# Rotary work between the first units, and a state-space stretch with triangle sums and two result banks

### What does this kernel compute?

```
ang = pos * inv; cos, sin = cos(ang), sin(ang)            # rotary, first block
dt = softplus(dt_raw + dt_bias); a = -exp(a_log)
xdt = x * dt;  adt = dt * a;  a_cs = cumsum(adt)          # per chunk of 128 tokens
decay[i, j] = exp(a_cs[i] - a_cs[j]) for j <= i, else 0
cb = cm @ bm.T
y_diag = (cb * decay) @ xdt
states = bm.T @ (xdt * exp(a_cs[-1] - a_cs))
y_off = (cm @ prev_state) * exp(a_cs)                     # second chunk only
y = (y_diag + y_off + x * d_skip) * silu(z); grouped RMS norm
ya = rmsnorm(gelu(u) * (tril(w_s) @ layernorm(gelu(v)) + b_s))
h = h + concat(ya, yb) @ w_out
```

### What does the change do?

- The rotary angles on VectorE, one block ahead of the first mix, are split: the angles follow the mix of unit 1, the two range reductions follow the mixes of units 2 and 4. The fills of two buffers move ahead of the first norm.
- The projection of the step sizes uses high and low weights side by side: one matmul of 32 columns in place of two of 16, and VectorE adds the two halves.
- The gated branch's transposes, with their copies on ScalarE and subtractions on VectorE, move from ahead of convolution unit 5 to behind it.
- The exponents of the decay are made on TensorE alone: GpSimd multiplies the steps by a strict triangle, and their product with the other triangle gives a_cs[i] - a_cs[j] for j <= i and 0 elsewhere. VectorE's subtractions and minima go, and ScalarE takes the exponential from PSUM in two halves.
- The off-diagonal products of the second chunk are made ahead of the four rounds, in the two banks of the states, and added to y there. The rounds write y to these two banks in turn.

```diff
-        w_dt_hi = sb("w_dt_hi", [P, KD, 16], F32R, m2)
-        w_dt_lo = sb("w_dt_lo", [P, KD, 16], F32R, m2)
+        w_dt_both = sb("w_dt_both", [P, KD, 2, 16], F32R, m2)
+        w_dt_hi, w_dt_lo = w_dt_both[:, :, 0, :], w_dt_both[:, :, 1, :]
...
+        after = sb("after", [P, P], F32, m2)
+        steps_in = [v[:, m, :].rearrange("p (h n) -> p h n", h=8) for v in (vg_rm, u_rm) for m in range(NHALF)]
...
+            for n in range(4):
+                m, g = divmod(n, 2)
+                if n == 0:
+                    pool.wait_ge(S("dt_adt"), AGAIN["dt_adt"][1] + 1)
+                    link(pool.tensor_scalar(after[:, :], consts[:, KIND["tri"], :], -1.0, 1.0, ALU.mult, ALU.add))
+                    pool.wait_ge(S("gm_y"), AGAIN["gm_y"][1] + 1)
+                if n == 2:
+                    pool.wait_ge(S("gm_tr"), 4)
+                pool.tensor_tensor(steps_in[n], after[:, :].unsqueeze(1).to_broadcast([P, 8, P]),
+                                   dt_s[:, 6, m, 8 * g:8 * g + 8].unsqueeze(2).to_broadcast([P, 8, P]),
+                                   ALU.mult).then_inc(S("ssm_steps"), 1)
...
-                    for n, (x, w) in enumerate(((x_hi, w_dt_hi), (x_hi, w_dt_lo), (x_lo, w_dt_hi))):
-                        mm = pe.matmul(pb[0][:, 16 * m:16 * m + 16], x[:, k, m * P:(m + 1) * P], w[:, k, :],
-                                       start=(k == 0 and n == 0), stop=(k == KD - 1 and n == 2))
+                    both = (pb[0][:, 32 * m:32 * m + 32], x_hi, w_dt_both[:, k, :, :].rearrange("p h n -> p (h n)"))
+                    low = (pb[0][:, 32 * m:32 * m + 16], x_lo, w_dt_hi[:, k, :])
+                    for n, (dst, x, w) in enumerate((low, both) if k else (both, low)):
+                        mm = pe.matmul(dst, x[:, k, m * P:(m + 1) * P], w, start=(k == 0 and n == 0),
+                                       stop=(k == KD - 1 and n == 1))
...
-                if j == 5:
-                    pe.wait_ge(S("gm_y"), AGAIN["gm_y"][1] + 1)
-                    turn_normed(u_rm, "gm_tr")
                 unit_t(FIRST["xbc"] + j, None, 8, x_hi, x_lo, (4 + j % 4,))
+            pe.wait_ge(S("gm_y"), AGAIN["gm_y"][1] + 1)
+            turn_normed(u_rm, "gm_tr")
...
             def decay_rows(n):
-                m, g = divmod(n, 2)
+                pe.wait_ge(S("ssm_steps"), n + 1)
                 for i in range(8):
-                    mm = pe.matmul(pb[i // 4][:, i % 4 * P:(i % 4 + 1) * P],
-                                   dt_s[:, 6, m, 8 * g + i:8 * g + i + 1].to_broadcast([P, P]),
+                    mm = pe.matmul(pb[i // 4][:, i % 4 * P:(i % 4 + 1) * P], steps_in[n][:, i, :],
                                    consts[:, KIND["tri"], :], start=True, stop=True)
                 mm.then_inc(S("ssm_row"), 1)
...
             decay_rows(0)
             fill_2("row")
             pe.wait_ge(S("ssm_stc"), AGAIN["ssm_stc"][1] + 2)
+            for g in range(2):
+                mm = pe.matmul(pb[2 + g][:, :], xbc_f[:, 10 + g, P:T], sstate[:, g, :], start=True, stop=True)
+            mm.then_inc(S("ssm_off"), 1)
             for n in range(4):
                 m, g = divmod(n, 2)
                 if n < 3:
-                    pe.wait_ge(S("ssm_diff"), AGAIN["ssm_diff"][1] + 2 * n + 2)
+                    pe.wait_ge(S("ssm_exp"), AGAIN["ssm_exp"][1] + 2 * n + 2)
                     decay_rows(n + 1)
-                if n:
-                    pe.wait_ge(S("ssm_yadd"), n)
-                if m:
-                    pe.matmul(pb[3][:, :], xbc_f[:, 10 + g, P:T], sstate[:, g, :], start=True,
-                              stop=True).then_inc(S("ssm_off"), 1)
                 fill_2(f"a{n}")
+                if n < 2:
+                    pe.wait_ge(S("ssm_offd"), n + 1)
+                else:
+                    pe.wait_ge(S("ssm_yadd"), n - 1)
                 pe.wait_ge(S("ssm_att"), AGAIN["ssm_att"][1] + n + 1)
                 for i in range(8):
                     h = 8 * g + i
-                    mm = pe.matmul(pb[2][:, i * 64:i * 64 + 64], att[n % 2][:, i, :], xd_rm[:, m, h * 64:h * 64 + 64],
+                    mm = pe.matmul(pb[2 + n % 2][:, i * 64:i * 64 + 64], att[n % 2][:, i, :], xd_rm[:, m, h * 64:h * 64 + 64],
                                    start=True, stop=True)
                 mm.then_inc(S("ssm_y"), 1)
...
-            act.wait_ge(S("ret_trig"), 1)
+            act.wait_ge(S("ret_trig"), 2)
...
-                if j == 5:
-                    turned_hi(0, "gm_tr", (0, 1, 2, 3), "gm_out", y2_hi, "gm_hi")
...
+            turned_hi(0, "gm_tr", (0, 1, 2, 3), "gm_out", y2_hi, "gm_hi")
...
-            behind_2("a0")
             for n in range(4):
-                act.wait_ge(S("ssm_min"), AGAIN["ssm_min"][1] + n + 1)
-                act.activation(att[n % 2][:, :, :], att[n % 2][:, :, :], ACT.Exp).then_inc(S("ssm_exp"), 1)
-                if n:
-                    behind_2(f"a{n}")
+                act.wait_ge(S("ssm_row"), AGAIN["ssm_row"][1] + n + 1)
+                if n >= 2:
+                    act.wait_ge(S("ssm_y"), n - 1)
+                for b in range(2):
+                    act.activation(att[n % 2][:, 4 * b:4 * b + 4, :], bank(b, 4), ACT.Exp).then_inc(S("ssm_exp"), 1)
+                behind_2(f"a{n}")
...
+            link(dve.memset(cmask[:, :, :], 1.0))
+            dve.memset(cmask[:, :, :].rearrange("p a (c n) -> p (a c) n", n=CHUNK)[:, :, 0:1], 0.0)
+            dve.memset(psh_flat[:, :].rearrange("p (g n) -> p g n", g=4)[:, :, 0:1], 0.0).then_inc(S("rw_init"), 1)
             norm(0, "mix_pre", lambda m: None)
             dve.wait_ge(S("first_hi"), 1)
...
+            def angles():
+                dve.wait_ge(S("trig_small"), 32)
+                link(dve.tensor_copy(posf[:, 0, :], posi[:, :]))
+                for m in range(NHALF):
+                    ins = dve.tensor_scalar(trig[:, 0, m, :], inv, posf[:, 0, m:m + 1], None, ALU.mult)
+                link(ins)
+            def reduced(i, quarter):
                 turns, rest = trig[:, 1, :, :], trig[:, 2 + i, :, :]
                 link(dve.tensor_scalar(turns, trig[:, 0, :, :], 1.0 / TWO_PI, quarter, ALU.mult, ALU.add))
                 link(dve.tensor_scalar(turns, turns, ROUND, None, ALU.add))
...
                     link(dve.scalar_tensor_tensor(out=rest, in0=turns, scalar=-part, in1=src, op0=ALU.mult, op1=ALU.add))
                     src = rest
                 link(dve.tensor_scalar(rest, rest, quarter * TWO_PI, PI_F32, ALU.add, ALU.min))
-                ins = dve.tensor_scalar(rest, rest, -PI_F32, None, ALU.max)
-                link(ins)
-            dve.tensor_scalar(trig[:, 0, :, :], trig[:, 0, :, :], 0.0, None, ALU.add).then_inc(S("ret_trig"), 1)
-            link(dve.memset(cmask[:, :, :], 1.0))
-            dve.memset(cmask[:, :, :].rearrange("p a (c n) -> p (a c) n", n=CHUNK)[:, :, 0:1], 0.0)
-            dve.memset(psh_flat[:, :].rearrange("p (g n) -> p g n", g=4)[:, :, 0:1], 0.0).then_inc(S("rw_init"), 1)
+                dve.tensor_scalar(rest, rest, -PI_F32, None, ALU.max).then_inc(S("ret_trig"), 1)
             def shift_mix(j, it):
...
                 for i in range(2):
                     dve.scalar_tensor_tensor(out=pm[:, 2 * j + i, :], in0=act_w[:, i, :], scalar=col("mu", 2 * j + i),
                                              in1=now[:, i, :], op0=ALU.mult, op1=ALU.add).then_inc(S("rw_pm"), 1)
+                if j == 1:
+                    angles()
+                elif j in (2, 4):
+                    reduced(j // 2 - 1, (j // 2 - 1) / 4)
...
-            link(dve.tensor_tensor(dt_s[:, 0, :, :], pb[0][:, 0:32].rearrange("p (m h) -> p m h", m=2), bias, ALU.add))
+            link(dve.tensor_reduce(dt_s[:, 0, :, :], pb[0][:, 0:64].rearrange("p (m two h) -> p m h two", m=2, two=2),
+                                   AX_X, ALU.add))
+            link(dve.tensor_tensor(dt_s[:, 0, :, :], dt_s[:, 0, :, :], bias, ALU.add))
...
-                if j == 5:
-                    turned_lo(0, "gm_hi", (0, 1, 2, 3), "gm_out", y2_hi, y2_lo, "gm_lo")
...
+            turned_lo(0, "gm_hi", (0, 1, 2, 3), "gm_out", y2_hi, y2_lo, "gm_lo")
...
-            def decays(n):
-                m, g = divmod(n, 2)
-                a = att[n % 2]
-                dve.wait_ge(S("ssm_row"), AGAIN["ssm_row"][1] + n + 1)
-                if n >= 2:
-                    dve.wait_ge(S("ssm_y"), n - 1)
-                for b in range(2):
-                    h = 8 * g + 4 * b
-                    dve.tensor_tensor(a[:, 4 * b:4 * b + 4, :], bank(b, 4),
-                                      dt_s[:, 7, m, h:h + 4].unsqueeze(2).to_broadcast([P, 4, P]),
-                                      ALU.subtract).then_inc(S("ssm_diff"), 1)
-                dve.wait_ge(S("ssm_diff"), AGAIN["ssm_diff"][1] + 2 * n + 2)
-                dve.tensor_scalar(a[:, :, :], a[:, :, :], 0.0, None, ALU.min).then_inc(S("ssm_min"), 1)
-            decays(0)
```

(35 more changed lines are left out.)

### What does the profiler show before the change?

The page is one execution under the profiler, slowest core; times in us unless marked ns, Lnnn a source line. Parts: engine busy times, 40 slices in busy tenths (PEclk is TensorE's granted clock), DMA queues, the critical chain, the costliest instruction groups (busy, mean ns, idle before and its releaser), DMA issues.

```text
span 1121.7 us, 19406 instructions
## 1 busy us (share of the span) xinstructions
PE 1087.1 (97%) x8044; PEld 962.1 (86%) x8044; DVE 742.4 (66%) x894; ACT 541.6 (48%) x589; POOL 182.0 (16%) x148
## 2 busy tenths in 40 slices
PE   7999999999999999999999999999999999999996
PEld 6978888989899999888888888889887888888875
DVE  6768655668677687456767645578875676765464
ACT  4474323533466666336544434534742465453352
POOL 1000270000011211001333300140000023322000
PEclk9999999999999999999999999999998999999999
DMA  8534233435445555554555555644432565555550
GB/s 283 171 119 151 77 110 107 152 123 201 171 155 182 185 187 188 188 181 158 187 187 187 188 188 188 209 150 151 150 113 77 186 197 187 187 188 188 191 185 37
DMA packets 125296, 185.29 MB, mean 165 GB/s; under 512 B 3185, under 2 KB 96673, under 8 KB 125233
## 3 DMA queue, kind: packets, MB, share of 16 engines
q1 hardware_dynamic: 123264, 177.73, 47.4%
q0 software_dynamic: 1968, 6.65, 1.8%
HBM read 183.31 MB, written 1.05 MB: 164 GB/s over the span
## 4 chain that ended last, share of the span: by engine, by line
PE 82%; DVE 11%; ACT 3%; issue 3%; DMA 0%; POOL 0%; SPq 0%; DVEq 0%; POOLq 0%; ACTq 0%
PE bank L612 27%; PE bank L599 22%; PE bank L572 17%; PE bank L664 5%; DVE w_lo L1615 4%; PE bank L849 2%; ACT w_hi L1245 1%; PE bank L703 1%; DVE xbc_f L2189 1%; PE bank L1195 1%; DVE x_both L1662 1%; PE bank L1093 1%; DVE x_both L1682 1%; PE bank L766 1%; PE bank L1172 0%
## 5 line engine op out<-in xcount | busy, mean ns | idle before, releaser
L1615 DVE TENSOR_TENSOR w_lo<-w_raw,w_hi 128x2048 fp32r<-128x2048 f32 x167 | 393.0, 2359 | 192.8 <-ACT w_hi L1245 192.7
L1245 ACT ACTIVATE w_hi<-w_raw 128x2048 fp32r<-128x2048 f32 x166 | 316.5, 1914 | 128.0 <-DMA w_raw<-in_ffn_w_down 87.7
L572 PE MATMUL bank<-x_both,w_hi 128*128 128x256 f32 x1344 | 244.0, 284 | 4.3 <-DVE w_lo L1615 2.9
L599 PE MATMUL bank<-x_both,w_hi 128*128 128x512 f32 x704 | 238.8, 393 | 1.2 <-DVE x_both L1662 1.2
L572 PEld LDWEIGHTS bank<-x_both,w_hi 128*128 128x128 f32 x1344 | 208.0, 190 | 6.0 <-issue 2.7
L572 PE MATMUL bank<-x_both,w_lo 128*128 128x256 f32 x672 | 190.0, 283 | 0.0
L599 PE MATMUL bank<-x_both,w_lo 128*128 128x256 f32 x704 | 183.5, 281 | 0.0
L599 PEld LDWEIGHTS bank<-x_both,w_hi 128*128 128x128 f32 x704 | 126.3, 188 | 23.3 <-issue 1.5
L599 PEld LDWEIGHTS bank<-x_both,w_lo 128*128 128x128 f32 x704 | 132.7, 188 | 7.4
L612 PE MATMUL bank<-w_hi,x_both 128*128 128x512 f32 x400 | 132.8, 403 | 0.0
L572 PEld LDWEIGHTS bank<-x_both,w_lo 128*128 128x128 f32 x672 | 127.8, 190 | 0.0
(11 more groups left out here) (434 smaller groups left out, 1497.7 us busy)
## 6 DMA issues: line engine op xcount, KB each, us to landing
w_raw<-in_w_in SPq DMA_DIRECT2D x45, 1024.0 KB, 5.0
w_raw<-in_ffn_w_up SPq DMA_DIRECT2D x44, 1024.0 KB, 5.0
w_raw<-in_ffn_w_down SPq DMA_DIRECT2D x33, 1024.0 KB, 4.9
w_raw<-in_ffn_w_gate SPq DMA_DIRECT2D x22, 1024.0 KB, 5.1
w_raw<-in_w_out SPq DMA_DIRECT2D x12, 1024.0 KB, 4.9
w_raw<-in_w_branch_ret SPq DMA_DIRECT2D x4, 1024.0 KB, 5.0
w_raw<-in_ple_w_gate SPq DMA_DIRECT2D x4, 1024.0 KB, 5.0
w_raw<-in_w_branch_rw SPq DMA_DIRECT2D x2, 1024.0 KB, 5.0
```

The source lines that it names most:

```text
L572: mm = pe.matmul(dst, w[:, w_slot, c0:c0 + P], x, start=(first and n == 0), stop=(last and n == 2))
L599: mm = pe.matmul(dst, w, x, start=(k == 0 and n == 0), stop=(k == KD - 1 and n == 1))
L1245: act.activation(w_hi[:, u % RING, :], w_raw[:, u % RING, :], ACT.Copy).then_inc(hi_split, 1)
L1615: dve.tensor_tensor(w_lo[:, u % RING, :], w_raw[:, u % RING, :], w_hi[:, u % RING, :], ALU.subtract).then_inc(lo_split, 1)
```

### What were the times without the change?

| What | Before |
|---|---|
| time, median of 3 runs | 1124.32 us |
| profiled execution: its own time / its span | 1123.91 us / 1121.7 us |
| TensorE (PE) busy | 1087.1 us, 97% |
| VectorE (DVE) busy | 742.4 us, 66% |
| ScalarE (ACT) busy | 541.6 us, 48% |
| GpSimd (POOL) busy | 182.0 us, 16% |
| mean granted clock of TensorE | 0.987 |
| chain that ended last | PE 82%, DVE 11%, ACT 3%, issue 3% |

### What was expected?

TensorE, busy for 97% of the span, sets the time. Gains of 3.4 + 2.4 + 0 + 1.0 - 0.3 = 6.5 us gave 1118 us, range 1111 to 1123; faster by over 0.5% at 0.57.

### What happened to the run time?

Faster: a run takes 0.84% less time than it did.

The changed kernel takes 1113.85 us (median of 10 runs, 1111.64 to 1115.92) against 1124.07 us for the kernel before in the same session (10 runs, 1119.39 to 1128.09). The ratio is 0.9916, with a 95% interval of 0.9897 to 0.9935: 7 to 12 us less. The profiled execution took 1113.51 us, its span is 1111.7 us.

What follows compares the result with a forecast made beforehand.

Steps and rivals of the forecast that it cites:

- start: Unit 2's first matmul: its 2.03 us wait for the low half and the slow pairs behind it both go, 3.4 us.
- step-size product: Its 48 matmuls of 16 columns cost 0.15 us each; the pairing leaves 32, a gain of 2.4 us.
- gating order: Transposes behind unit 5 lose their 0.8 us wait, but ScalarE's copies make SiLUs some 0.8 us late: zero.
- state-space stretch: Moving the off-diagonal pair forward gains 1.0 us; exchanging the attention wait for one on exponentials gives minus 0.3 us.
- the low clock behind the last wait: After the last attention multiply, which follows an addition: about 2 us of the 2.23 us wait and its low clock stay.
- a new wait: Second row sums wait for the first exponentials (TensorE 827.7, their end 828.7 us), replacing a 0.7 us attention wait: minus 0.3.
- the low clock behind the wait: After unit 2's wait, pairs take 0.68 instead of 0.40 us until about 31 us; some 1.4 us, expected to go.

### Why was the prediction right, and where it was short?

The forecast was 1118 us and faster, from four terms (start 3.4 us, step-size product 2.4, gating order 0, state-space stretch 0.7). The kernel is faster, 1113.85 against 1124.07 us, so the direction held; the gain of some 10 us was larger than the 6.5 us summed. The step that failed is the last: the forecast had the low clock behind the last wait of the state-space stretch stay and a new wait come up, and got 0.7 us where the traces show 4.4.

**Main cause.** TensorE sets the time, and in three places it has fewer waits and less work, with less of its work at low clock. In the profiled executions the changed kernel is 3.0 us ahead behind the recurrent stretch (the start), wins 3.5 us at the step-size product, 0.3 at the gated branch and 4.4 in the state-space stretch; 0.9 us is lost between 500 and 640 us, in streamed matmuls that the change does not touch, as in two other traces of these experiments. The granted clock over the span (0.987 before, 0.992 after) makes about 29 us at the low level before and 17 to 18 after. Work at the low level goes at about half the pace (streamed matmuls start 0.43 us apart instead of 0.23), so in this pair of executions some 6 of the 10 us are low clock (an estimate).

(1) State-space stretch: 42.62 us in all three kernels that had both halves of this part, 45.5 to 47.0 in the five that had none (46.0 on average), 3.4 us less; with this part alone put back as it was, the changed kernel takes 1117.11 instead of 1113.85 us. (2) Step-size product: 3.49 us instead of 7.10, or 6.6 on average over six executions of the old form; the pairing alone gives 1119.73 us, 0.28% less (0.03 to 0.53%). (3) Start: the first wait for a low half (2.03 us) and the low clock behind it go, 3.9 us at the low-rank stage with this move alone; the move alone gives 1120.43 us, 0.17% less (from 0.36% less to no change).

**Start, forecast 3.4 us: right as far as it went.** With the rotary work behind the mixes, VectorE subtracts unit 2 by 22.9 us instead of 27.3 and the pairs of matmuls stay at 0.40 us. The forecast left out two things. About 0.8 us comes back later: with the move alone TensorE, 3.9 us ahead, meets a wait of 0.54 us (1.09 in the changed kernel) at one instruction of the recurrent stretch, where no engine holds it. And the low clock behind the wait, 1.4 us of the forecast, is not in every execution: of the six traces with the old start, all with the wait, two ran on at full clock.

**Step-size product, forecast 2.4 us: about right, by a wrong price.** The forecast took 0.15 us a matmul, the mean of 48, for the 16 that go. That mean mixes two levels: about 0.11 us at full clock and 0.21 at low, which came 3.3 us into the product. At 0.11 us the 16 matmuls are worth 1.8 us. With the pairing alone TensorE gained 1.9 us by the point where the result is needed: the clock was low about as long as before (6.8 us) and fell on what stands behind the product. In the changed kernel it was low there for 3.4 us only, and the gain was 3.5. That 2.4 lies between is luck. The Trainium skill, in "TensorE: Matmul & The Clock Gate", section "What's actually happening", says that the engine's clock has two levels, 1.2 and 2.4 GHz, granted by its recent activity. The trace agrees on the factor: streamed matmuls of 512 columns start 0.23 us apart at full clock and 0.43 at low. It shows one thing more: the clock fell with TensorE busy throughout, in a stretch of matmuls of 16 columns.

**Gating order, forecast zero: nearly right, not for its reason.** Alone it takes 0.9 us off its stretch, and leaving it out of the whole gives the same median. The forecast had the SiLUs, late behind ScalarE's copies (4 us; 3.0 in the trace), make up for the wait that goes. In the whole a new wait of 0.44 us appears, but for VectorE's subtractions; the SiLUs had ended before TensorE came.

**State-space stretch, forecast 0.7 us: too small by a factor of five.** Two steps failed. First, the forecast had TensorE wait about a microsecond for the first exponentials. Its arrival time there leaves room for one of the two off-diagonal products (1.0 us); the two take 1.88 us, which is just what the wait needed. Triangle sums without the early products do have that wait, 1.63 us, and the early products without the triangle sums make TensorE wait 1.69 us for the first attention product, where it waited 0.74 before. Each half alone gains nothing (1123.40 and 1122.51 us against 1121.63): each hides the wait that the other makes. Second, the forecast said that the low clock behind the last wait would stay. The wait did, 2.01 us against 2.23, since the last attention product still follows an addition. But the low clock ends 4.8 us after it instead of 10.4. Counted in the two traces from start to start, the 4.4 us are: off-diagonal products 0.8, the first attention wait with the product behind it 1.0, the last wait 0.2, the last product with xdt 1.1 (3.28 to 2.15), the fillers behind it 1.2 (12.1 to 10.9). Part of this varies with the execution: in the five traces of the unchanged code the clock was low for 6.8 us in three (45.5 to 45.6 us) and for 10.2 in two (46.6 and 47.0 us), against 3.4 in all three of the new. With low clock at half pace, some 1 us of the gain is waits and instructions, and 1.7 to 3.4 us are low clock.

**How much is low clock, over all executions.** Executions of one kernel differ by up to 10 us, and the granted clock that is recorded with each accounts for it: of 31 executions of the kernel before in one session the fastest took 1115.93 us at 0.994, the slowest 1126.03 at 0.985, and 0.009 of 1120 us is 10.1 us. So (1 - clock) times the span is an estimate of what low clock costs an execution, and what is left is about the time that it would take at full clock. Change of both, by means, against the kernel before in the same session:

| Kernel | time at full clock, us | cost of low clock, us |
|---|---|---|
| rotary move alone | -2.4 | +1.3 |
| paired product alone | -0.5 | -1.8 |
| both halves of the state-space part alone | -1.1 | 0.0 |
| gating order alone | -0.7 | -2.1 |
| all but the state-space part | -3.5 | -1.8 |
| all but the gating order | -4.3 | -3.8 |

The standard error is 0.2 to 0.6 us for the first and about 1 for the second. The first column of the four single parts adds up to 4.7 us. The changed kernel's own time at full clock is 1104.7 us against 1109.3 to 1109.8 of the kernel before in the three sessions with recorded clocks, 4.6 to 5.1 less, and low clock costs it 9.1 us against 11.9 to 13.2: half of the gain is waits and instructions, and 3 to 4 us are low clock. It also explains two times that fitted no trace: the 2.8 us of the gating order alone are mostly low clock, and the state-space part alone has its 1.1 us, hidden in executions that differ by 8.

**What stays open.** Why low clock costs less in the changed kernel, but no less with the state-space part alone, though the profiled executions of both have the same short low clock in that stretch, no run shows: only the profiled executions tell where the clock was low.

### What carries over to other kernels?

On an engine that is busy for 97% of the span, ask of every wait and every streak of narrow matmuls also what the clock does behind it; a mean duration over two clock levels is the price of neither, and low clock that leaves the removed instructions may fall on the next ones. Two halves of a change that each make a wait may hide each other's, so put them back one at a time out of the whole as well as one at a time into the kernel before. Where executions differ by more than the effect, the length of one stretch, compared over many kernels that share its code, tells more than the total time, and the granted clock of each execution tells how much of a difference is low clock.

### What did the runs show that was not expected?

TensorE's clock fell during a product of back-to-back 16-column matmuls, without any wait, 3.3 us after its start in the kernel before; over six executions of one and the same product its place differed from 2.5 to 5.0 us, and the product took 5.59 to 7.83 us. The Trainium skill, in "TensorE: Matmul & The Clock Gate", section "What you observe", says of the clock's rise under back-to-back matmuls that its point differs from run to run. Here it is the point of the fall that differs.

Behind a wait of about 2 us low clock lasted 4.8 us in the changed kernel but 7.4 us when only the early products were in place, though the instructions behind the wait and the wait (2.01 us) were the same. No run shows why.

Coming earlier can cost: with the start moved, a wait without a releaser came up ahead of the last 11 of 128 small matmuls of the recurrent stretch in the changed kernel (1.09 us), with that move alone (0.54 us) and in the changed kernel without its state-space part (1.10 us). It came up too with the state-space part alone (0.81 us), whose start was the old one but kept full clock, so that TensorE was early as well. In the changed kernel without its gating order TensorE was 3.7 us early and did not wait there. It was not tried what makes it.
